# Two column tiles in turn within each weight block of the feed-forwards' up projections

### What does this kernel compute?

```python
def swiglu(h, w_up, w_down):
    a, u = jnp.split(h @ w_up, 2, axis=-1)
    return (jax.nn.silu(a) * u) @ w_down

# in each layer
y = swiglu(modulate(x, sh1, sc1), w_ffn1_up, w_ffn1_down)
x = post_norm(x, FFN_RES * y, g1, ln_g, ln_b)      # layer norm of ALPHA*x + (1+gate)*y
h = modulate(x, sh2, sc2)
...  # the mixer, post_norm, then the second feed-forward in the same way
```

### Which lines change?

In the first half of each feed-forward, block j is handled by a new function. For each k it issues the matmul of tile 0 and the one of tile 512 with the same weights, first for all of `a`, then for all of the up part. So two units go through TensorE together: it waits for both of their tiles, both earlier silus and both earlier products, and signals both units at the end of a phase. The second halves, the other engines' programs, the banks and the buffers stay.

```diff
@@ pe_ffn
                 e.wait_ge(d_wup[w % 3], 16 * (w // 3 + 1))
-                for lo, n in tiles:
+                if hi == 0:
+                    pe_ffn_pair(e, f, j, wt, f_h)
+                for lo, n in tiles if hi > 0 else ():
                     u = UP[f, hi, j, lo]
                     if j == 0:
                         pe_wait_mod(e, li, lo)
-                        if hi == 1 and lo == 1024:
+                        if lo == 1024:
                             e.wait_ge(a_mu, LNT[li, 512] + 1)
                             e.wait_ge(v_var, LNT[li, 512] + 1)
-                        if hi == 0 and lo == 0 and f > 0:
-                            pe_ffn_enter(e, f)
...
+    def pe_ffn_pair(e, f, j, wt, f_h):
+
+        u = UP[f, 0, j, 0]
+        if j == 0:
+            pe_wait_mod(e, FFN_LI[f], 0)
+            pe_wait_mod(e, FFN_LI[f], 512)
+            if f > 0:
+                pe_ffn_enter(e, f)
+        if u >= 2:
+            e.wait_ge(a_silu, u)
+        for k in range(KC):
+            for i in range(2):
+                m = e.matmul(bank((u + i) % 2, 512), lhsT=wt[:, 0, k, :], rhs=f_h[:, k, i * 512:i * 512 + 512], start=(k == 0), stop=(k == KC - 1))
+                if k == KC - 1:
+                    m.then_inc(p_upa, 1)
+        if u >= 2:
+            e.wait_ge(v_g, u)
+        for k in range(KC):
+            for i in range(2):
+                m = e.matmul(bank(2 + (u + i) % 2, 512), lhsT=wt[:, 1, k, :], rhs=f_h[:, k, i * 512:i * 512 + 512], start=(k == 0), stop=(k == KC - 1))
+                if k == KC - 1:
+                    m.then_inc(p_upu, 1)
```

### Where does the old version spend its time?

One profiled execution on the slowest core, in us unless ns is written; L12 is line 12 of the kernel. 1 busy time (PEld: TensorE's weight loads), 2 busy tenths in 40 slices (PEclk: granted clock), 3 DMA queues, 4 the chain that ended last, 5 costly groups with the idle time before them and its releaser, 6 DMA issues.

```text
span 3610.2 us, 59260 instructions; the slowest of 8 cores (3569.9 to 3610.2 us)
## 1 busy us (share of the span) xinstructions
PE 3106.3 (86%) x20761; PEld 1592.8 (44%) x20761; DVE 1303.8 (36%) x2486; ACT 1347.6 (37%) x2344; POOL 526.1 (15%) x714
## 2 busy tenths in 40 slices
PE   1799898899857998999799899888788877998995
PEld 1344444344423444544344444434477753443442
DVE  0121311556632214216411231276555547313213
ACT  1212222645554223215631331342366656323213
POOL 0010100011100100103400000155522200000000
PEclk9899999888977999999999999999788789999998
DMA  6774665345564845737644333523577630444432
GB/s 127 150 125 78 111 119 97 47 71 71 71 123 77 140 73 96 134 70 179 201 81 74 62 64 68 95 79 93 107 143 139 140 73 4 78 72 85 91 64 72
DMA packets 218479, 346.91 MB, mean 96 GB/s; under 512 B 67712, under 2 KB 152096, under 8 KB 217936
## 3 DMA queue, kind: packets, MB, share of 16 engines
q0 software_dynamic: 114544, 241.93, 41.1%
q1 hardware_dynamic: 103648, 101.19, 9.5%
HBM read 533.85 MB, written 51.10 MB: 162 GB/s over the span
## 4 chain that ended last, share of the span: by engine, by line
PE 68%; DVE 9%; ACT 8%; issue 7%; DMA 5%; SPq 2%; DVEq 0%; POOL 0%; ACTq 0%; POOLq 0%
PE psF L817 17%; PE psF L792 16%; PE psF L797 15%; PE psF L2103 3%; PE psF L1893 3%; DVE f_t L595 2%; DVE f_t L597 2%; PE psF L1095 2%; PE psF L2117 2%; PE psF L1169 1%; PE psF L1087 1%; DVE x L542 1%; SPq L646 1%; ACT x L607 1%; DMA x<-xin 1%
## 5 line engine op out<-in xcount | busy, mean ns | idle before, releaser
L792 PE MATMUL psF<-f_h,f_wup 128*128 128x512 bf16 (+1 forms) x3520 | 711.1, 342 | 87.6 <-ACT f_sa L869 62.6
L797 PE MATMUL psF<-f_h,f_wup 128*128 128x512 bf16 (+1 forms) x3520 | 702.5, 339 | 1.7 <-DVE f_g L918 0.4
L817 PE MATMUL psF<-f_g,f_wdn 128*128 128x512 bf16 (+1 forms) x3520 | 647.5, 338 | 8.0 <-DVE f_g L918 8.0
L918 DVE TENSOR_TENSOR f_g<-psF,f_sa 128x512 bf16<-128x512 f32 (+1 forms) x440 | 253.0, 587 | 1023.4 <-PE psF L797 847.9
L869 ACT ACTIVATE f_sa<-psF 128x512 f32<-128x512 f32 (+1 forms) x440 | 224.5, 510 | 752.4 <-PE psF L792 752.0
L792 PEld LDWEIGHTS psF<-f_h,f_wup 128*128 128x128 bf16 x3520 | 298.9, 98 | 423.4 <-issue 106.9
L797 PEld LDWEIGHTS psF<-f_h,f_wup 128*128 128x128 bf16 x3520 | 302.1, 98 | 343.5 <-issue 15.1
L817 PEld LDWEIGHTS psF<-f_g,f_wdn 128*128 128x128 bf16 x3520 | 295.5, 97 | 346.3 <-issue 12.4
L542 DVE SCALAR_TENSOR_TENSOR x<-psF,mods,x 128x512 f32<-128x512 f32 x192 | 144.1, 750 | 667.3 <-PE psF L817 607.6
L558 ACT ACTIVATE f_z<-x 128x512 bf16<-128x512 f32 (+1 forms) x200 | 108.7, 544 | 616.2 <-DVE x L542 612.4
L724 POOL DMA_DIRECT2D f_wup<-w_up x176 | 93.9, 535 | 1016.7 <-PE psF L797 950.9
(11 more groups left out here) (229 smaller groups left out, 3406.0 us busy)
## 6 DMA issues: line engine op xcount, KB each, us to landing
f_wup<-w_up POOLq DMA_DIRECT2D x176, 512.0 KB, 7.1
f_wdn<-w_dn POOLq DMA_DIRECT2D x64, 704.0 KB, 7.0
ada_w<-w_ada POOLq DMA_DIRECT2D x64, 512.0 KB, 6.1
qscr<-q_st SPq DMA_DIRECT2D x96, 128.0 KB, 1.7
t_v<-vscr SPq DMA_DIRECT2D x16, 768.0 KB, 6.8
t_qz<-qscr SPq DMA_DIRECT2D x64, 192.0 KB, 4.0
g_w<-w_in_v POOLq DMA_DIRECT2D x10, 1024.0 KB, 10.8
g_w<-w_in_r POOLq DMA_DIRECT2D x10, 1024.0 KB, 10.7
```

What stands on the lines that cost most here:

```text
L792: m = e.matmul(pa, lhsT=wt[:, 0, k, :], rhs=f_h[:, k, lo - h0:lo - h0 + n], start=(k == 0), stop=(k == KC - 1))
L797: m = e.matmul(pu, lhsT=wt[:, 1, k, :], rhs=f_h[:, k, lo - h0:lo - h0 + n], start=(k == 0), stop=(k == KC - 1))
L817: m = e.matmul(Y, lhsT=f_wdn[w % 2][:, kk, :], rhs=f_g[:, kk, lo - h0:lo - h0 + n], start=(kk == 0), stop=(kk == NJ - 1))
L918: e.tensor_tensor(out=f_g[:, j, lo - h0:lo - h0 + n], in0=bank(2 + u % 2, n), in1=f_sa[u % 2][:, 0:n], op=ALU.mult).then_inc(v_g, 1)
```

### How long did it take before?

| what | value |
|---|---|
| median of 3 runs | 3620.22 us (3595.08 to 3623.53) |
| the profiled execution | 3611.81 us |
| its span on the slowest core (7) | 3610.2 us |
| spans of the 8 cores | 3569.9 to 3610.2 us |
| TensorE busy | 3106.3 us (86% of the span) |
| ScalarE, VectorE busy | 1347.6 us (37%), 1303.8 us (36%) |
| L792 and L797, the up projections | 711.1 and 702.5 us busy, 3520 matmuls each |
| idle before L792 and L797 | 87.6 and 1.7 us |
| L817, the down projections | 647.5 us busy |
| chain that ended last | TensorE 68%, VectorE 9%, ScalarE 8%, issue 7%, DMA 5% |

### What was expected?

TensorE was taken to set the pace in the first halves; 14 + 16 + 6 + 3.5 + 2 = 41 us of added time on its path gave 3658 us, range 3632 to 3678 us.

### Did it help?

New time over old: 1.0145, so slower.

The kernel with the pairs took 3667.47 us (median), the kernel before 3621.88 us; the ratio is 1.0145, with a 95% interval of 1.0088 to 1.0203, so about 52 us (32 to 74). Here and in the experiments each median counts the slow executions too (one of four here, 3928.84 us before and 3984.09 after, at a lower granted clock), the ratio only the fast ones (3595.08 to 3623.53 us before, 3659.45 to 3670.22 after). The profiled execution took 3670.22 us.

A forecast was written before the change was run, and what follows sets the result against it.

The forecast's parts named there:

- The waits: Next pair waits for the second silu where layer-norm items run: 14 us (512 columns, f = 3), 16 us (16 columns, f = 1, 3).
- The step that failed: In the first halves, matmuls were put at 0.216 us each and the layer-norm waits added as 14 + 16 us.
- The start of f = 0: First pair waits for tile 512's eight modulations, 6 us; TensorE gets one unit less far while ScalarE awaits x, 3.5 us.
- The halves' ends: At each first half's end two products follow the last matmul instead of one: 0.5 us, four times, 2 us.
- No gain from shared weights: In the first halves each matmul keeps its own, already hidden weight load, so sharing weights frees nothing on the path.
- the way to the other side: First-half matmuls sharing weights or alternating banks run closer than 0.216 us: 5% off is 30 us, ending near 3604 us.

### Why the direction was right and the size too small

**The main cause.** ScalarE's fixed order in f = 1 and f = 3 is silu of the first tile, a layer-norm item, silu of the second tile. The item needs VectorE, and VectorE's own part stands behind the first tile's product, which needs its up part. With the tiles in turn, that up part is ready only one matmul before the whole pair is, so TensorE has nothing left to do while product, two VectorE steps, one ScalarE step and a silu run. With both silus moved ahead of the items and the paired matmuls kept, f = 3's first up half went from 193.0 us back to 155.9 (155.6 before) and f = 1's from 174.1 to 162.4 (162.0), and the whole kernel came down from 1.0145 of the time before to 1.0039. With the pairs in f = 3 alone the loss was 35 us of the 52.

**The waits: right, to a few tenths.** The prediction said that the next pair waits for the second silu in the blocks that have layer-norm items. It put 3.5 us on each of the four waits with 512 columns and about 2 on each of the eight with 16, 30 us in all. The trace after has 22.3 us in f = 3 and 7.7 in f = 1, 30.0 us, the longest 3.5.

**The step that failed: the price of a wait was taken to be its own length.** The sum went by 0.216 us a matmul on both sides of a wait, so it had no term for matmuls that run slower behind one. f = 3 lost 37.4 us with 22.3 us of waits and f = 1 lost 12.0 with 7.7. The difference is 19.4 us, and about 17 us of it are matmuls at half pace behind the waits. On the slowest core the eight gate phases behind f = 3's waits took 6.26, 6.47, 4.89, 5.30, 5.30, 3.61, 5.30 and 5.30 us for 16 matmuls, and the four of f = 1 took 3.61, 5.30, 5.30 and 3.61. Measured against 3.61, the phase behind a wait at full clock (3.45 where no wait stands before it), that is 13.5 + 3.4 = 16.9 us. The granted clock was 0.71 to 0.89 on average over the first 86 us of f = 3, a mix of its levels 1.2 and 2.4 GHz, where it had been 1.00 but for the first 14 us. With the waits filled by matmuls whose result nobody reads, f = 3's half took 13.4 us less and f = 1's 3.6 us less, 17.0 of the 19.4, so the idling is what brought the half clock. The other 2.4 us were not taken apart. Before the change the first 8 matmuls of f = 3 already took 3.57 us instead of 1.73 (the chain, start us, us, what), behind a stretch of 60 us in which TensorE had been busy for only 41.9:

```profile
3055.74 3.57 PE psF L792 x8
...
3061.69 1.73 PE psF L792 x8
```

So the trace before held a sign of this price, and the sum did not use it. The Trainium skill, on its page "TensorE: Matmul & The Clock Gate", section "HAM oscillation — how this bites in real kernels", tells of a kernel whose waits between groups of matmuls throttle the array anew, so that each next group starts slow; the trace here agrees with that mechanism, with 6.26 us against 3.45, though not behind every wait: 3 of the 12 were followed by full pace.

**The start of f = 0: right, slightly small.** It was priced at 9.5 us, from eight more modulations ahead of the first pair (6) and one unit less done while ScalarE waits for x (3.5). The first matmul came 6.5 us later (80.8 us against 74.3, median of the cores), and f = 0's first down matmul 10.6 us later. The longest wait of TensorE in that half, for the silu that stands behind the loading of x, grew from 19.0 to 24.4 us (median of the cores), 5.4 us where 3.5 was put down. Why it grew by more was not tested. Moving the items behind both silus did not help here: f = 0's first down matmul came 12.2 us later than before.

**The halves' ends: small, as said.** For two products instead of one behind a half's last matmul 0.5 us each was put down; f = 2, for which nothing else was put down, lost 0.6.

**No gain from shared weights: right.** The number of weight loads stayed at 20761, and paired matmuls in steady flow take 0.216 us, as unpaired ones did; the way to the other side, closer matmuls, did not occur. The Trainium skill, on the page "TensorE: Matmul & The Clock Gate", section "Wait — 56ns, not 53.3ns?", gives 215.7 ns from start to start for 512 columns at full clock and 426.7 at half. The trace agrees: 3.45 / 16 = 0.216 us in steady flow, and in a slow gate phase of f = 3 after the change the weight loads start at 3087.12, 3087.55, 3087.97 and 3088.40, 0.427 us apart.

The sum of the first up halves' losses, 10.6 + 12.0 + 0.6 + 37.4 = 60.6 us, lies within the interval of the ratio (32 to 74 us). Against these stages the forecast of 41 us was short by about the clock's share, which was not in it. The time of the whole kernel does not show that: 41 us lies in the interval too, and 3658 us was forecast and 3667.47 measured. That they are so close with a term of 17 us missing is in part luck; the times before, from which the forecast set out, differ by 28 us among themselves (3595.08 to 3623.53).

### What carries over to other kernels?

When work for two units is merged on one engine, look at what the other engines do between those two units: an item there that waits for the first unit's last result now waits for both, and it blocks the second. Reorder those engines' programs together with the merge; in this kernel that took the price of f = 1 and f = 3 from 49 us to under 1. And price a wait of TensorE that recurs, here every 9 to 13 us, at more than its length: here 30.0 us of waits cost 49.4 us of stage time.

### What did the hardware show that was not expected?

Waits as short as 1.7 us were followed by the half clock, but not each of them. In f = 1 after the change the four waits of 2.07, 2.20, 1.68 and 1.76 us were followed by gate phases of 3.61, 5.30, 5.30 and 3.61 us (the chain, start us, us, what):

```profile
1116.11 3.61 PE psF L836 x16
...
1125.38 5.30 PE psF L836 x16
...
1136.19 5.30 PE psF L836 x16
...
1147.09 3.61 PE psF L836 x16
```

The length of the wait alone does not decide it: the shortest was followed by a slow phase and one of 2.07 us was not, and on two of the eight cores two waits of 3.5 us in f = 3 were followed by full pace. What does decide was not tested. The second surprise: TensorE got 17.0 us back by doing more, with 120 extra matmuls put where it would otherwise have waited.
